# Hymba hybrid layer on eight cores: two rows of x ahead of the branch, and the attention gate's weights behind the prefix

## The chip, the cores and the metric

The kernel runs on all 8 cores of one Trainium2 chip, as one program. The metric is the device time of the slowest core in microseconds (us). The cores don't exchange data. Each of the four batches is given to a pair of cores: the even core computes the first 34 chunks of 128 positions, the odd core the last 30.

## The reference

One layer: a root-mean-square norm, one input projection to eight column groups, sliding-window attention with sinks, retention (a linear recurrence over chunks of 128), a gate for each, an output projection, the residual, and a final norm.

```
h = rmsnorm(x, norm_g[l])
proj = jnp.einsum('bsd,de->bse', h, w_in[l])
aq, ak, av, az, rq, rk, rv, rz = jnp.split(proj, cuts, axis=-1)
a = sliding_window_attention(aq, ak, av, att_sinks[l]) * jax.nn.silu(az)
r = retention(rq, rk, rv, ret_gn_g[l]) * jax.nn.silu(rz)
mix = jnp.concatenate([a, r], axis=-1)
x = x + jnp.einsum('bse,ed->bsd', mix, w_out[l])
return rmsnorm(x, final_g)
```

(Reshapes are left out.) BATCH is 4, SEQ 8192, D_MODEL 1024; the columns are aq 512, ak 128, av 128, az 512, rq 256, rk 256, rv 512, rz 512. az and rz are the columns of the attention's and the retention's gate. Retention's state at a chunk is the decayed sum over all chunks before it, which is why an odd core has to do something with the 34 chunks ahead of its own.

## The kernel before, in words

Both kinds of core run from one program: a branch on the core's number (`by_core`, L1549) leads each engine to the even plan (`NP=0`, `NM=34`) or to the odd plan (`NP=34`, `NM=30`). The odd plan's code stands behind the even plan's. Ahead of the branch SyncE (SP) issues only five transfers (L1573 to L1578): chunk 0 of x, two small tables, and the two pieces of the weights "wk".

**The prefix** (odd cores): for the 34 chunks ahead of its own a core computes only the retention's state. Iteration c of the loop has on PE: `T(c + 2)`, the transposes of chunk c+2 (L506); `K(c)`, its key projection (L520); `G(c - 3)`, which sums key times row in four PSUM banks (L549). A chunk's rows are first cast to bf16, by POOL (L1440), every fourth one by ACT (L914), from chunk 33 on by DVE; ACT squares every row for the norm (`sqx`, L905). DVE evicts the transposes (L1127) and rotates the keys of two chunks at a time (`rot_pre`, L1138 to L1145), with tables that POOL makes (`tables`, L1449 to L1464) from `cs_pre`. Behind `tables(0)` POOL clears some buffers (L1514 to L1517) before it casts chunk 4. T(35) is the last transpose: then come the main chunks' first projections, and in `G_out`, `GTs` and `GF` (L576) the prefix's sum is turned into the state.

**Loads.** All transfers are issued by SP, in one fixed order. x lies in 7 slots (`xs`): chunk c's load waits until chunk c-7 has been squared and cast. The weights come in 30 pieces of 512 KB, each staged in float32 and then cast to bf16, rv's by DVE and the others by ACT (`cast_w`, L891; two instructions for a piece of az, rz or aq). The order of an odd core is wk 0, 1; rv, akv, rq and aq mixed as pieces 2 to 13; az as 14 to 17; rz as 18 to 21; wo (the output projection) as 22 to 29. The function `cast_at` gives the prefix iteration c in which piece i is cast, and the load is issued five iterations ahead (`cast_at(P, done["w"]) - 5 <= c`). A piece is staged in a slot that an earlier piece must have left: `load_w` waits for that piece's cast. Of wo, pieces 22, 24, 25 and 26 take the slots of pieces 16 (az), 17 (az), 18 and 19 (rz).

**The main loop**, 30 steps on an odd core, has all projections, attention and retention of a chunk. In front of its first step, ACT has a fixed list: `sq_k(-1)`, `aq(0)`, two `G_out`, `sq_k(0)`, the casts of rz 0 and 1, `ev_rv(0)`, the eviction of half of GT (L1011). In step 0 follow `exp_sink` (L952, waits for DVE's L1203), a square, the two exponentials (L959), `aq(1)`, `sq_k(1)`, the cast of rz 2 (piece 20), `ev_rv(1)`, rz 3 (piece 21), `state_bf(-1)` (L966) and two tanh (L936). PE's `P_az(0)` and `P_rz(0)` (L520) need all of az and all of rz.

```
for c in range(NP):
    x_upto(c + 6)
    while done["w"] < EARLY + 4 and cast_at(P, done["w"]) - 5 <= c:
        w_upto(done["w"] + 1)
```

Of the kernel before, what the change touches and what calls it, by code (L numbers as in the profile page):

```python
# [17 lines left out]
D = 1024  # L18
NCORES = 8
SEQ = 8192  # L20
CH = 128
# [63 lines left out]
EARLY = 14  # L85
# [18 lines left out]
def build_program(plans):  # L104
# [6 lines left out]
    def dram(name, shape, dt, kind="ExternalInput"):  # L111
        return nc.dram_tensor(name, list(shape), dt, kind=kind).ap()

    x_d = dram("x_all", [NTOT * CH, D], F32)
# [17 lines left out]
    def slots(name, n, shape, dt):  # L132
        return [sb(f"{name}{i}", shape, dt) for i in range(n)]
# [23 lines left out]
    xs = slots("xs", NX, [128, DE], F32)  # L157
# [53 lines left out]
    def sem(name):  # L211
        return es.enter_context(nc.semaphore(name))
# [6 lines left out]
    q_x = [sem(f"q_x{i}") for i in range(NX)]  # L219
# [36 lines left out]
    def wslot(i):  # L256

        return i % 8 if i < LATE else WO_SLOTS[i - LATE]
# [63 lines left out]

    def cast_at(P, i):

        return (i - 1) * (P.NP - 6) // (EARLY - 2) if i < EARLY else P.NP - 4 + i - EARLY

    def y_of(P, m):

# [21 lines left out]
    def sp_program(e, P):  # L350
# [25 lines left out]
        def load_tb(m):  # L376
            if m >= NM:
                return
            k = m % NTB
            if m < NTB:  # L380
                if NP and k:
                    e.wait_ge(v_rotw, NP // 2)
            else:
                e.wait_ge(v_rotw, NP // 2 + m - NTB + 1)
            e.dma_start(out=tb[TB_ORDER[k]], in_=tab_d[m * CH:(m + 1) * CH, :]).then_inc(q_tb[k], 16)

        def load_sinks():
            for t, d in ((gn_col[:, 0:4], gn_d), (sinks[:, :], snk_d)):
                e.dma_start(out=t, in_=d[:, :]).then_inc(q_sink, 16)

        def load_consts():
            for t, d in ((causal[:, :], cz_d), (cdtab[:, :], cd_d), (masks[:, :], msk_d)):
                e.dma_start(out=t, in_=d[:, :]).then_inc(q_const, 16)

        def load_fg():
            e.dma_start(out=fg_rep[:, :], in_=fg_d[:, :]).then_inc(q_fg, 16)
# [29 lines left out]
            e.dma_start(out=out_d[m * CH:(m + 1) * CH, :], in_=yy[m % 2][:, 0:D]).then_inc(q_out[m % 2], 16)  # L426

        NW = len(P.order)
        done = {"w": 2, "x": 1}

        def w_upto(n):
            while done["w"] < min(n, NW):
                load_w(done["w"])
                done["w"] += 1

        def x_upto(n):
            while done["x"] < min(n, NP + NM):
                load_x(done["x"])
                done["x"] += 1

        if NP:
            x_upto(2)
            e.dma_start(out=gate_all[:, 0:1024], in_=cs_d[:, 0:1024]).then_inc(q_cs[0], 16)
            e.dma_start(out=dkt[:, 0:NP * 4], in_=dk_d[:, 0:NP * 4]).then_inc(q_dk, 16)
            x_upto(5)
            for c in range(NP):
                x_upto(c + 6)
                while done["w"] < EARLY + 4 and cast_at(P, done["w"]) - 5 <= c:
                    w_upto(done["w"] + 1)
                if c == 4:  # L450
                    e.dma_start(out=gate_all[:, 1024:NP * 64], in_=cs_d[:, 1024:NP * 64]).then_inc(q_cs[1], 16)
                if c == NP - 5:
                    load_tb(0)
                    load_sinks()
            x_upto(NP + 3)
            w_upto(EARLY + 4)
            load_consts()
            w_upto(LATE)
            load_fg()
            load_tb(1)  # L460
        else:
            w_upto(4)
            x_upto(2)
            w_upto(7)
            load_sinks()
            w_upto(10)
            load_tb(0)
            x_upto(3)
            w_upto(EARLY)
            load_tb(1)  # L470
            w_upto(EARLY + 4)
            load_consts()
            w_upto(LATE)
            load_fg()
# [390 lines left out]
    def act_program(e, P):  # L865
# [3 lines left out]
        def cast_w(upto):  # L869

            while at["i"] < min(upto, len(P.order)):
                i = at["i"]
                at["i"] += 1
                g, part = P.order[i]
                if caster(g, part) != "a":
                    continue
                e.wait_ge(q_w[wslot(i)], wnth(i))
                if i == 0:
                    e.wait_ge(v_gs, 1)
                if g == "wo":  # L880
                    wait_home(e, P, part)
                    if part == 4:
                        e.wait_ge(v_gnc, 2)
                blocks = cast_dst(g, part)
                n = 1024 // len(blocks)
                for k, (kb, dst) in enumerate(blocks):
                    src = wstage[wslot(i)][:, k * n:(k + 1) * n]
                    if g == "wo":
                        t = e.activation(out=dst, in_=src, func=AF.Copy, scale=gn_col[:, kb:kb + 1])
                    else:  # L890
                        t = e.activation(out=dst, in_=src, func=AF.Copy, scale=g_col[:, kb:kb + 1])  # L891
                t.then_inc(a_w, 1)
# [98 lines left out]
        if NP:  # L991
            sqx(0)
            cast_w(2)
            sqx(1)
            sqx(2)
            for c in range(NP):
                rows(c + 3)
                if c + 3 < NP + 2:
                    sqx(c + 3)
                for i in range(2, EARLY + 4):  # L1000
                    if cast_at(P, i) == c:
                        cast_w(i + 1)
            sq_k(-1)
            aq(0)
            G_out(0)
            G_out(1)
            sq_k(0)
            cast_w(EARLY + 6)
            ev_rv(0)
            e.wait_ge(p_GT, 1)  # L1010
            e.activation(out=GT[:, 0:1024], in_=bank[BK_GT[0]].bitcast(BF16)[:, 0:1024], func=AF.Copy).then_inc(a_G, 1)  # L1011
        else:
            sqx(0)
            cast_w(4)
            sqx(1)
            cast_w(7)
            aq(0)
            cast_w(10)
            sq_k(0)
            cast_w(EARLY)  # L1020
# [524 lines left out]
    def by_core(e, program):  # L1545
        if len(plans) == 1:
            program(e, plans[0])
            return
        with e.If((e.partition_id() & 1) == 0):  # L1549
            program(e, plans[0])  # L1550
        with e.Else():
            program(e, plans[1])
# [17 lines left out]
    @block.sync  # L1570
    def _(e):

        e.dma_start(out=xs[0][:, 0:D], in_=x_d[0:CH, :]).then_inc(q_x[0], 16)  # L1573
        e.dma_start(out=g_col[:, :], in_=g_d[:, :]).then_inc(q_g, 16)
        e.dma_start(out=ident_bf[:, :], in_=idb_d[:, :]).then_inc(q_ident, 16)
        for i in range(2):
            r = PIECE0["wk"] + i
            e.dma_start(out=wstage[i][:], in_=w_d[r * 128:(r + 1) * 128, :]).then_inc(q_w[i], 16)  # L1578
        by_core(e, sp_program)

    es.close()
# [145 lines left out]
```

## Time and profile before

| | |
|---|---|
| time, median of 3 runs | 598.3 us (597.08 to 600.33) |
| the profiled execution | 595.77 us |
| its span on the slowest core (5) | 593.8 us |
| odd cores (34 prefix and 30 main chunks) | 592.7 to 593.8 us |
| even cores (34 main chunks) | 584.1 to 585.1 us |
| PE busy, core 5 | 547.1 us, 92% of the span |
| DVE busy, core 5 | 470.7 us, 79% |
| ACT and POOL busy, core 5 | 330.0 and 212.8 us |
| one main step in the steady state | about 15.3 us |

The span is what the trace covers, from the first to the last instruction; the profiled execution took 2.0 us more than it. Its time lies 2.5 us under the median of the other runs. On an odd core the first 20 us are the branch and the first loads, the prefix runs to about 113 us, the main loop from about 125 us to the end.

### The profile page before, as it was taken

Reading aid. Unit: us, or ns where it says so; the run is one execution under the profiler, and the core shown is the slowest. Engines: PE = TensorE matmul, PEld = TensorE weight load, DVE = VectorE, ACT = ScalarE, POOL = GpSimd, SP = SyncE. Lnnn points to the kernel's source line nnn. Section 1 sums busy time; section 2 is a strip of 40 time slices with the busy share of each in tenths; the row PEclk is TensorE's granted clock in tenths of the full one; section 3 lists DMA queues with packets and bytes.
Section 4 is the critical chain, followed back from the end, with each engine's and each line's share of the span. In section 5 each row is a group of like instructions: output and inputs, shape, how many; then the busy total and the mean of one; then the engine's idle time right before and its main releaser. Section 6 shows DMA issues by size and latency. Waiting matters only on the chain.

```text
span 593.8 us, 15400 instructions; the slowest of 8 cores (584.1 to 593.8 us)
## 1 busy us (share of the span) xinstructions
PE 547.1 (92%) x4769; PEld 330.3 (56%) x4769; DVE 470.7 (79%) x951; ACT 330.0 (56%) x586; POOL 212.8 (36%) x273
## 2 busy tenths in 40 slices
PE   0389988889999999999999999999999999999984
PEld 0266665656555555555555555555555555555541
DVE  1198999657788888888888888888888888888786
ACT  3448777276855555555555555555555555555442
POOL 1488876123422222232323333333333333333221
PEclk9989999999999999999999999999999999999999
DMA  3999999458656666555766555875666675664232
GB/s 115 284 327 367 341 382 386 160 130 240 130 137 132 143 143 141 139 140 108 146 138 141 136 136 135 131 140 129 136 144 142 144 144 143 142 143 108 72 72 107
DMA packets 115863, 99.05 MB, mean 167 GB/s; under 512 B 95040, under 2 KB 95424, under 8 KB 115776
## 3 DMA queue, kind: packets, MB, share of 16 engines
q1 hardware_dynamic: 115776, 97.98, 63.6%
q8 instruction: 44, 0.72, 0.5%
q14 instruction: 43, 0.35, 0.2%
HBM read 59.42 MB, written 15.73 MB: 127 GB/s over the span
## 4 chain that ended last, share of the span: by engine, by line
PE 82%; DVE 7%; issue 5%; POOL 2%; SPq 2%; DMA 1%; ACT 1%; DVEq 0%; POOLq 0%; ACTq 0%
PE ps L520 39%; PE ps L714 16%; PE ps L527 12%; PE ps L744 3%; PE ps L670 2%; PE ps L549 2%; PE ps L506 1%; DMA xs<-x_all 1%; PE ps L754 1%; PE ps L684 1%; PE ps L687 1%; PE ps L638 1%; PE ps L698 1%; DVE PT L1145 1%; DVE rotu L1138 1%
## 5 line engine op out<-in xcount | busy, mean ns | idle before, releaser
L520 PE MATMUL ps<-Wa,hT 128*128 128x512 bf16 (+2 forms) x896 | 145.8, 317 | 0.4 <-ACT PT L959 0.4
L1486 POOL TENSOR_TENSOR gns<-gns,neghalf 128x4 f32<-128x4 f32 x30 | 30.6, 1018 | 288.6 <-DVE gns L1215 288.6
L520 PE MATMUL ps<-Wb,hT 128*128 128x512 bf16 x480 | 108.7, 379 | 0.6 <-DVE yy L1290 0.6
L714 PE MATMUL ps<-Wo,mixT 128*128 128x512 bf16 x464 | 104.9, 379 | 0.0
L520 PEld LDWEIGHTS ps<-Wa,hT 128*128 128x128 bf16 x896 | 75.8, 98 | 51.8 <-issue 0.6
L1480 POOL TENSOR_SCALAR_AFFINE_SELECT PT<-PT 128x1024 bf16<-128x1024 bf16 x60 | 78.5, 1330 | 18.3 <-ACT PT L959 18.1
L959 ACT ACTIVATE PT<-ps,negC 128x1024 bf16<-128x1024 f32 x60 | 63.6, 1111 | 27.6 <-PE ps L744 27.6
L936 ACT ACTIVATE gate<-ps 128x512 f32<-128x512 f32 x60 | 35.8, 598 | 73.6 <-PE ps L520 73.5
L905 ACT ACTIVATE junk<-xs 128x1025 bf16<-128x1025 f32 x64 | 67.4, 1053 | 16.6 <-DMA xs<-x_all 15.5
L520 PEld LDWEIGHTS ps<-Wb,hT 128*128 128x128 bf16 x480 | 45.7, 98 | 50.4 <-issue 1.1
L714 PEld LDWEIGHTS ps<-Wo,mixT 128*128 128x128 bf16 x464 | 44.2, 98 | 47.9
L527 PEld LDWEIGHTS ps<-hT,Wb 128*128 128x128 bf16 x960 | 53.7, 98 | 12.2 <-issue 12.1
L527 PE MATMUL ps<-hT,Wb 128*128 128x128 bf16 x960 | 58.8, 219 | 0.0
L1173 DVE CAST kT<-ps 128x128 bf16<-128x128 f32 x31 | 9.0, 292 | 52.3 <-ACT sqk L921 52.3
L930 ACT ACTIVATE rv<-ps 128x512 bf16<-128x512 f32 x30 | 17.9, 598 | 49.8 <-PE ps L520 49.8
L1209 DVE SCALAR_TENSOR_TENSOR gate<-gate,ps 128x512 f32<-128x512 f32 x60 | 41.0, 684 | 5.2 <-ACT gate L936 5.2
L1290 DVE TENSOR_TENSOR yy<-ps,xs 128x512 f32<-128x512 f32 x58 | 39.6, 683 | 0.0
L1299 DVE SCALAR_TENSOR_TENSOR yy<-yy,stat,fg_rep_s 128x1024 f32<-128x1024 f32 x29 | 37.0, 1275 | 0.0
L1138 DVE TENSOR_TENSOR rotu<-ps,tb 128x512 f32<-128x512 f32 x47 | 32.0, 682 | 1.7 <-PE ps L520 1.7
L1120 DVE TENSOR_SCALAR hh<-xs,stat 128x1024 bf16<-128x1024 f32 x28 | 31.0, 1108 | 1.8 <-POOL stat L1431 1.8
L1140 DVE TENSOR_TENSOR rotw<-ps,tb 128x512 f32<-128x512 f32 x47 | 31.9, 680 | 0.0
L980 ACT ACTIVATE junk<-yy 128x1025 bf16<-128x1025 f32 x29 | 30.7, 1059 | 0.0
(135 smaller groups left out, 898.6 us busy)
## 6 DMA issues: line engine op xcount, KB each, us to landing
xs<-x_all SPq DMA_DIRECT2D x64, 512.0 KB, 10.5
out<-yy SPq DMA_DIRECT2D x29, 512.0 KB, 3.1
wstage<-w_all SPq DMA_DIRECT2D x18, 512.0 KB, 9.4
tb<-tabs SPq DMA_DIRECT2D x30, 256.0 KB, 4.8
Wo<-w_all SPq DMA_DIRECT2D x10, 512.0 KB, 13.2
yy<-w_all SPq DMA_DIRECT2D x2, 512.0 KB, 5.5
gate<-cs_pre SPq DMA_DIRECT2D x1, 576.0 KB, 17.9
gate<-cs_pre SPq DMA_DIRECT2D x1, 512.0 KB, 6.5
```

Source lines behind the costliest of these rows:

```text
L520: t = e.matmul(dst, lhsT=hT3[h][:, kb * 128:(kb + 1) * 128], rhs=W[:, kb, w0:w0 + n], start=(kb == 0), stop=(kb == 7))
L527: t = e.matmul(dst, lhsT=W[:, kb, w0:w0 + 128], rhs=hT3[h][:, kb * 128:(kb + 1) * 128], start=(kb == 0), stop=(kb == 7))
L714: t = e.matmul(bank[(BK_O0, BK_O1)[half]], lhsT=mixT[m % 2][:, kb * 128:(kb + 1) * 128], rhs=Wo[:, kb, half * 512:(half + 1) * 512], start ...
L905: e.activation(out=junk[0][:, 0:D + 1], in_=xs[c % NX][:, 0:D + 1], func=AF.Square, accum_out=to).then_inc(a_sqx, 1)
L936: e.activation(out=gate[m % 2][:, gi * 512:(gi + 1) * 512], in_=bank[(BK_AZ, BK_RZ)[gi]], func=AF.Tanh, scale=0.5).then_inc(a_tanh, 1)
L959: e.activation(out=PT[m % 2][blk][:], in_=pair[(BK_PV, BK_SC1)[blk]], func=AF.Exp, bias=negC[m % 2][:, 0:1], scale=ATT_SCALE).then_inc(a_e ...
L1138: e.tensor_tensor(out=u, in0=src, in1=cC.unsqueeze(2).to_broadcast([128, 8, 2, 32]), op=ALU.mult).then_inc(v_rotu, 1)
L1140: e.tensor_tensor(out=w, in0=src, in1=cS.unsqueeze(2).to_broadcast([128, 8, 2, 32]), op=ALU.mult).then_inc(v_rotw, 1)
L1209: e.scalar_tensor_tensor(out=g_, in0=g_, scalar=1.0, in1=bank[(BK_AZ, BK_RZ)[gi]], op0=ALU.add, op1=ALU.mult).then_inc((v_az, v_rz)[gi], 1)
L1290: e.tensor_tensor(out=y_of(P, m)[:, half * 512:(half + 1) * 512], in0=bank[(BK_O0, BK_O1)[half]], in1=xs[c % NX][:, half * 512:(half + 1) ...
L1299: e.scalar_tensor_tensor(out=y_of(P, m)[:, hs], in0=y_of(P, m)[:, hs], scalar=stat2[m % 2][:, 2:3], in1=fg_rep[:, hs], op0=ALU.mult, op1=A ...
L1480: e.affine_select(out=PT[m % 2][blk][:], in_=PT[m % 2][blk][:], pattern=[[0, 8], [-sgn, 128]], compare_op=op, fill=0.0, base=0, channel_mu ...
```

## The change

Three places change together.

First, SP issues chunks 1 and 2 of x ahead of the branch, one behind each piece of wk. Both plans get this; `done["x"]` starts at 3, so the plans don't load them again.

Second, in the prefix, `cast_at` spreads only pieces 2 to 13 over the iterations, and over 30 in place of 28 of them. The pieces come at iterations 2, 5, 7, 10, 12, 15, 17, 20, 22, 25, 27, 30, where they were at 2, 4, 7, 9, 11, 14, 16, 18, 21, 23, 25, 28.

Third, az (pieces 14 to 17), which was loaded in the loop and cast in iterations 30 to 33, is loaded behind the loop's last rows, and cast in the list ahead of step 0: az 0 and 1 where rz 0 and 1 stood, az 2 and 3 behind the eviction of GT. The casts of rz 0 and 1 move to step 0, in front of rz 2.

```
@@ cast_at
-        return (i - 1) * (P.NP - 6) // (EARLY - 2) if i < EARLY else P.NP - 4 + i - EARLY
+        return (i - 1) * (P.NP - 4) // (EARLY - 2)
@@ sp_program
-        done = {"w": 2, "x": 1}
+        done = {"w": 2, "x": 3}
...
-                while done["w"] < EARLY + 4 and cast_at(P, done["w"]) - 5 <= c:
+                while done["w"] < EARLY and cast_at(P, done["w"]) - 5 <= c:
                     w_upto(done["w"] + 1)
@@ act_program
-                for i in range(2, EARLY + 4):
+                for i in range(2, EARLY):
                     if cast_at(P, i) == c:
                         cast_w(i + 1)
...
             sq_k(0)
-            cast_w(EARLY + 6)
+            cast_w(EARLY + 2)
             ev_rv(0)
             e.wait_ge(p_GT, 1)
             e.activation(out=GT[:, 0:1024], in_=bank[BK_GT[0]].bitcast(BF16)[:, 0:1024], func=AF.Copy).then_inc(a_G, 1)
+            cast_w(EARLY + 4)
@@ the sync block, ahead of by_core
             e.dma_start(out=wstage[i][:], in_=w_d[r * 128:(r + 1) * 128, :]).then_inc(q_w[i], 16)
+            c = i + 1
+            e.dma_start(out=xs[c][:, 0:D], in_=x_d[c * CH:(c + 1) * CH, :]).then_inc(q_x[c], 16)
```

How the instructions stand on SP ahead of the branch, before (x_all is x in memory, xs its slots, w_all the weights, wstage a staging slot):

```order
L1573 DMA xs<-x_all 128x1024
L1574 DMA g_col_s<-g_col 128x8
L1575 DMA ident_bf_s<-ident_bf 128x128
L1578 DMA wstage<-w_all 128x1024 x2
L1549 TENSOR_LOAD partition_id_ptr
L1549 TENSOR_LOAD partition_id
```

and of the change:

```order
L1576 DMA ident_bf_s<-ident_bf 128x128
L1579 DMA wstage<-w_all 128x1024
L1581 DMA xs<-x_all 128x1024
L1579 DMA wstage<-w_all 128x1024
L1581 DMA xs<-x_all 128x1024
L1550 TENSOR_LOAD partition_id_ptr
L1550 TENSOR_LOAD partition_id
```

Two loads of 512 KB now stand between wk and the read of the core's number. In the odd plan SP's first rows were, before (gate is where cs_pre, the prefix's rotation tables, is put; Wo is a staging slot in the area of the output weights):

```order
L374 DMA xs<-x_all 128x1024
L443 DMA gate<-cs_pre 128x1024
L444 DMA dkt<-dk_pre 128x136
L374 DMA xs<-x_all 128x1024 x4
L362 DMA wstage<-w_all 128x1024 x2
L374 DMA xs<-x_all 128x1024 x2
L362 DMA Wo<-w_all 128x1024
L374 DMA xs<-x_all 128x1024 x2
L362 DMA Wo<-w_all 128x1024
L451 DMA gate<-cs_pre 128x1152
L374 DMA xs<-x_all 128x1024 x2
```

and of the change:

```order
L443 DMA gate<-cs_pre 128x1024
L444 DMA dkt<-dk_pre 128x136
L374 DMA xs<-x_all 128x1024 x3
L362 DMA wstage<-w_all 128x1024 x2
L374 DMA xs<-x_all 128x1024 x2
L362 DMA Wo<-w_all 128x1024
L374 DMA xs<-x_all 128x1024 x2
L451 DMA gate<-cs_pre 128x1152
L374 DMA xs<-x_all 128x1024
L362 DMA Wo<-w_all 128x1024
L374 DMA xs<-x_all 128x1024 x2
```

The tables come first now, and piece 5 has moved behind chunk 10. On ACT, the list ahead of step 0 and step 0's first rows, before, from `sq_k(0)` (yy holds G and GT here; L891 is a cast of weights):

```order
L921 ACTIVATE sqk<-ps 128x128
L891 ACTIVATE Wb<-wstage,g_col_s 128x512 x4
L930 ACTIVATE rv<-ps 128x512
L1011 ACTIVATE yy<-ps 128x1024
L952 ACTIVATE esk<-sinks,negC 128x8
L905 ACTIVATE junk,stat<-xs 128x1025
L959 ACTIVATE PT_0<-ps,negC 128x1024
L959 ACTIVATE PT_1<-ps,negC 128x1024
L925 ACTIVATE aqT<-ps 128x512
L926 ACTIVATE sqq<-ps 128x512
L921 ACTIVATE sqk<-ps 128x128
L891 ACTIVATE Wb<-Wo,g_col_s 128x512 x2
```

and of the change:

```order
L891 ACTIVATE Wb<-Wo,g_col_s 128x512 x4
L930 ACTIVATE rv<-ps 128x512
L1011 ACTIVATE yy<-ps 128x1024
L891 ACTIVATE Wb<-wstage,g_col_s 128x512 x4
L952 ACTIVATE esk<-sinks,negC 128x8
L905 ACTIVATE junk,stat<-xs 128x1025
L959 ACTIVATE PT_0<-ps,negC 128x1024
L959 ACTIVATE PT_1<-ps,negC 128x1024
L925 ACTIVATE aqT<-ps 128x512
L926 ACTIVATE sqq<-ps 128x512
L921 ACTIVATE sqk<-ps 128x128
L891 ACTIVATE Wb<-wstage,g_col_s 128x512 x4
```

Four cast instructions have come in between GT and `exp_sink`, and four more in front of rz 2, whose two follow the last row shown.

## Rows read from the trace of the kernel before

**Rows 1.** The page's first line, and its row on the loads of x.

```profile
span 593.8 us, 15400 instructions; the slowest of 8 cores (584.1 to 593.8 us)
...
xs<-x_all SPq DMA_DIRECT2D x64, 512.0 KB, 10.5
```

**Rows 2.** Cores: span and mean granted clock.

```profile
core 5: 593.8 us, clock 0.995
core 6: 585.1 us, clock 0.976
```

**Rows 3.** Windows, core 5: length, busy by engine, clock, DMA share, GB/s.

```profile
9.00:14.00 5.00, 1.01 (x8) 0.78 (x8) 1.51 (x2) 3.81 (x7) 1.45 (x11) 1.00 0.08 10
...
20.00:30.00 10.00, 5.31 (x40) 4.26 (x40) 2.81 (x5) 5.73 (x11) 6.20 (x18) 1.00 0.96 328
...
60.00:70.00 10.00, 8.91 (x81) 6.61 (x82) 9.58 (x17) 8.73 (x17) 8.28 (x13) 1.00 1.00 352
```

**Rows 4.** Timeline of SP, core 5 (start, length, line, op).

```profile
2.46 0.90 SPq L1578 DMA_DIRECT2D wstage<-w_all  x2
...
14.46 0.33 SPq L374 DMA_DIRECT2D xs<-x_all  x1
...
98.00 0.84 SPq L362 DMA_DIRECT2D wstage<-w_all  x2
```

**Rows 5.** The branch, line 1549, core 5 (durations in ns, first and last start).

```profile
L1549 POOLq COMPARE_BRANCH  x1: 45/45/45, 3.4 to 3.4; - x1
...
L1549 SPq COMPARE_BRANCH  x1: 45/45/45, 9.3 to 9.3; - x1
```

**Rows 6.** Timeline of POOL, core 5, with idle time before and its releaser.

```profile
9.84 0.10 POOL L1493 MEMSET neghalf<- 128x8 f32 x1 [9.14 <-issue]
...
19.07 1.04 POOL L1440 CAST hh<-xs 128x1024 bf16<-128x1024 f32 x1 [7.77 <-DMA xs<-x_all]
...
23.50 1.04 POOL L1440 CAST PT<-xs 128x1024 bf16<-128x1024 f32 x1 [3.39 <-DMA xs<-x_all]
...
29.91 1.04 POOL L1440 CAST mixT<-xs 128x1024 bf16<-128x1024 f32 x1
...
50.73 1.04 POOL L1440 CAST mix<-xs 128x1024 bf16<-128x1024 f32 x1 [0.23 <-DMA xs<-x_all]
```

**Rows 7.** Timeline of PE, core 5: T(13), T(35), P_az(0) with P_rz(0).

```profile
53.19 0.61 PE L506 MATMUL ps<-ident_bf_s,mix 128*128 128x128 bf16 x8
...
110.84 0.61 PE L506 MATMUL ps<-ident_bf_s,PT 128*128 128x128 bf16 x8 [0.98 <-DVE PT L1120]
...
135.43 3.62 PE L520 MATMUL ps<-Wb,hT 128*128 128x512 bf16 x16
```

**Rows 8.** Timelines of core 3: SP's first load behind the branch; T(13), T(35).

```profile
11.68 0.33 SPq L374 DMA_DIRECT2D xs<-x_all  x1
...
52.63 0.61 PE L506 MATMUL ps<-ident_bf_s,mix 128*128 128x128 bf16 x8
...
110.29 0.61 PE L506 MATMUL ps<-ident_bf_s,PT 128*128 128x128 bf16 x8 [0.98 <-DVE PT L1120]
```

**Rows 9.** Timeline of ACT, core 5: chunk 10's square, then around step 0.

```profile
44.88 1.06 ACT L905 ACTIVATE junk<-xs 128x1025 bf16<-128x1025 f32 x1 [3.61 <-DMA xs<-x_all]
...
121.55 2.55 ACT L891 ACTIVATE Wb<-wstage,g_col_s 128x512 bf16<-128x512 f32 x4
...
124.48 1.01 ACT L1011 ACTIVATE yy<-ps 128x1024 bf16<-128x1024 bf16 x1
127.31 0.30 ACT L952 ACTIVATE esk<-sinks,negC 128x8 f32<-128x8 f32 x1 [1.82 <-DVE negC L1203]
...
131.67 1.35 ACT L891 ACTIVATE Wb<-Wo,g_col_s 128x512 bf16<-128x512 f32 x2
...
136.86 0.42 ACT L966 ACTIVATE Sbfp<-Sst 128x256 bf16<-128x256 f32 x1 [1.54 <-DVE Sst L1280]
...
139.15 0.60 ACT L936 ACTIVATE gate<-ps 128x512 f32<-128x512 f32 x1 [1.13 <-PE ps L520]
```

More of the change, by code:

```diff
@@ L323, in cast_at @@
     def cast_at(P, i):
-        return (i - 1) * (P.NP - 6) // (EARLY - 2) if i < EARLY else P.NP - 4 + i - EARLY
+        return (i - 1) * (P.NP - 4) // (EARLY - 2)
     def y_of(P, m):
@@ L428, in sp_program @@
         NW = len(P.order)
-        done = {"w": 2, "x": 1}
+        done = {"w": 2, "x": 3}
         def w_upto(n):
@@ L447, in sp_program @@
                 x_upto(c + 6)
-                while done["w"] < EARLY + 4 and cast_at(P, done["w"]) - 5 <= c:
+                while done["w"] < EARLY and cast_at(P, done["w"]) - 5 <= c:
                     w_upto(done["w"] + 1)
@@ L999, in act_program @@
                     sqx(c + 3)
-                for i in range(2, EARLY + 4):
+                for i in range(2, EARLY):
                     if cast_at(P, i) == c:
@@ L1007, in act_program @@
             sq_k(0)
-            cast_w(EARLY + 6)
+            cast_w(EARLY + 2)
             ev_rv(0)
@@ L1011, in act_program @@
             e.activation(out=GT[:, 0:1024], in_=bank[BK_GT[0]].bitcast(BF16)[:, 0:1024], func=AF.Copy).then_inc(a_G, 1)
+            cast_w(EARLY + 4)
         else:
@@ L1578, in _ @@
             e.dma_start(out=wstage[i][:], in_=w_d[r * 128:(r + 1) * 128, :]).then_inc(q_w[i], 16)
+            c = i + 1
+            e.dma_start(out=xs[c][:, 0:D], in_=x_d[c * CH:(c + 1) * CH, :]).then_inc(q_x[c], 16)
         by_core(e, sp_program)
```

## The prediction

> **What bounds the kernel now.** I read the spans of the cores first, then the page. The page's first line gives the slowest core's span, 593.8 us [rows 1]; the cores show that it is an odd one, and that the even ones end 8.7 us sooner (585.1 for the slowest of them) [rows 2]. So only odd cores count until something costs the even ones 8.7 us. The profiled execution took 595.77 us, its span and 2.0 us around it; the median of the runs is 598.3. I make the sum as a difference and take it off both.
>
> Next the start of core 5. SP issues wk at 2.46 and its first load behind the branch at 14.46 [rows 4]. In between, from 9 to 14 us, the DMA engines moved 10 GB/s at a busy share of 0.08; from 20 to 30 they moved 328 GB/s at 0.96 [rows 3] (in a window's row the five busy times are PE, PE's weight load, DVE, ACT and POOL, and the last three numbers are clock, DMA share and GB/s). POOL is ready at 9.84, casts chunk 0, and then idles 7.77 us for chunk 1 and 3.39 us for chunk 2 [rows 6]. These are the waits the change is aimed at. They are not the only ones: behind chunk 2 POOL still has tables and buffers to clear until it casts chunk 4 at 29.91 [rows 6].
>
> Then what is late after that. ACT waited 3.61 us for chunk 10, which landed at 44.88 [rows 9], and POOL 0.23 us for chunk 13 at 50.73 [rows 6]. So the loads set the pace to about 50 us. From there it is DVE, busy 9.58 of 10 us between 60 and 70, where PE is at 8.91 [rows 3]. T(13) starts at 53.19 and T(35) at 110.84 on core 5, 57.65 us apart [rows 7]; on core 3 it is 52.63 and 110.29, 57.66 us [rows 8]. The second half of the prefix has a length of its own, and a gain at T(13) should be found at T(35).
>
> **The change part by part.**
>
> *Two rows ahead of the branch.* 2 x 512 KB are 1.05 MB. At 328 GB/s that is 3.2 us by which the stream behind the branch is shorter; the DMA engines have the room for it ahead of the branch.
>
> Against it: SP reads the core's number later. Two issues at 0.45 us (0.90 for two [rows 4]) are 0.9 us. The fetch of the odd plan's code can become slower too: it took SP 5.1 us from its compare at 9.3 to 14.46, with the DMA engines nearly idle, and POOL 6.4 us from 3.4 to 9.84, beside traffic [rows 3 to 6]. So a fetch beside traffic is 0 to 1.3 us dearer; I take 0.6 and have SP 1.5 us late. How much of it reaches the rows? The two cores give one end: core 3's SP was behind the branch at 11.68, 2.78 us ahead of core 5, and at T(13) only 0.56 us of that was left [rows 4, 7, 8], a fifth: the cores that start late catch up, as if they shared a rate. The other end is all of it. I take a third, 0.5 us, near the measured end. So chunk 13 lands 3.2 - 0.5 = 2.7 us earlier. Had the fifth held for the 3.2 us too, the gain would be nearly nothing; that is a rival below.
>
> T(13) can gain more than its row does: it started at 53.19, 1.4 us after chunk 13's cast had ended (50.73 + 1.04) [rows 6, 7]. I count 1.2 us of that as slack, and the rest as the hand-over between the engines; so the row allows 3.9 us. Chunk 4, behind the tables and the clearing, is no limit: cs_pre now comes first in the stream. I take 3.3 us for T(13), between the landing alone (2.7) and landing with slack (3.9), and the same for T(35). DVE's work in the prefix is the same in amount, its rv casts only stand one or two iterations later; I cost that at nothing, and it is worth 0.5 us either way, since DVE is what is full there.
>
> The Trainium skill, in Runtime: NRT & Kernel Launch, section Instruction fetch mechanics, says that a taken branch to code outside the window forces a DMA fetch before the engine can go on. The trace agrees in this, that POOL stood 6.4 us; by that rule the two rows lie in the fetch's way. DMA: Bandwidth & Descriptors, section Queues, rings and completion order, says that an engine takes turns between its queues packet by packet, by which the fetch would not stand behind the whole 1.05 MB. The first would raise the lateness above 1.5 us, the second leave it near 0.9.
>
> *Pieces 2 to 13 spread over two iterations more.* Piece 5's load goes behind chunk 10's, so chunk 10 has another 0.52 MB less ahead of it (1.6 us at 328 GB/s). By chunk 11 that is gone. It takes the peak off the wait for chunk 10 (3.61 us [rows 9]); I count nothing further.
>
> *az's loads behind the last rows.* 2.1 MB leave the late prefix, where DVE is the bound: nothing. They are issued behind chunk 38, about where rz's stood, at 98.0 [rows 4], and with the gain before that some us earlier; their cast comes at 121.55 [rows 9], and a load of x lands after 10.5 us at the median [rows 1]. With a cover of over 10 us, nothing.
>
> *az's casts out of the loop.* Four pieces less for ACT in the last four iterations, where DVE and PE set the pace: nothing.
>
> *The casts ahead of step 0.* az 0 and 1 take the 2.55 us of rz 0 and 1 at 121.55: no change. az 2 and 3 come behind GT, which ended at 125.49: four instructions, 2.55 us [rows 9], to 128.0. `exp_sink` started at 127.31 after idling 1.82 us for DVE [rows 9], so it starts at 127.9, 0.6 us late. Queued behind it are a square, both exponentials and `aq(1)`; PE waits for the first exponential before its projection of step 1, so the 0.6 us is on the path.
>
> rz 0 and 1 now come in front of rz 2, which was cast from 131.67 [rows 9]. With the 0.6: three pieces from 132.3 to 136.1, `ev_rv(1)` to 136.6, rz 3 to 137.9. PE's P_az(0) and P_rz(0) run from 135.43 [rows 7], the second half from about 137.2, or 137.8 with the 0.6: its wait for rz 3 is 0 to 0.2 us. The first idle of 1.54 us ahead of `state_bf` [rows 9] is filled, and so is part of the 1.13 us ahead of the second tanh. I take 0.7 us for all of the hand-over. SP waits for the casts of rz 0 and 1 (to about 134.9) with the loads of wo, and behind these stands the transposing load of step 2's rows; it waits for P_rz(0) too, which ends at 139.05 (135.43 + 3.62 [rows 7]), so 4 us of cover remain.
>
> *Even cores.* They wait for weights at their start; chunk 2 is 0.52 MB more ahead of these, 1.6 us of their 8.7.
>
> **The sum:** -3.3 + 0.7 = -2.6 us. The profiled execution of 595.8 would become 593.2, the median of 598.3 becomes 595.7, 0.43% less. Half a percent (3.0 us) is about what a measurement of this kernel tells from no change.
>
> **The rivals.**
>
> 1. *The slack is used in full, and the branch is hardly later* (0.9 us, a fifth of it). T(35) gains 3.9 to 4.5 us, less 0.6: -3.3 to -3.9, 594.4 to 595.0. For it: DMA was idle from 9 to 14. Against: DVE has no slack to let T(13)'s gain through unchanged.
>
> 2. *The lead is lost again.* Core 3's head start of 2.78 us was worth 0.55 at T(35) [rows 7, 8]. If the 3.2 us fare alike, 0.6 is left, and 0.7 is paid: +0.1, 598.4. Against it: the head start moved the time of bytes, the change takes bytes out, on all cores at once.
>
> 3. *Slower: the branch eats it.* If reads and fetches run beside the traffic, SP's lateness is 0.9 + 1.3 and as much again for the reads of the number, some 3.5 us, and if all of it counts, the 3.2 us are gone: +0.3 +0.7 = +1.0, 599.3. Beyond 2.5 us of lateness that counts in full, the change is slower than before. To pass 0.5% it has to be 5.5 us. This is the mechanism of the rule on taken branches in the Trainium skill's Runtime: NRT & Kernel Launch.
>
> 4. *ACT's backlog grows*: rz 3 comes later than 137.9 and P_rz(0), the state and the first tanh pile up. Each 1 us of it costs 1 us; with 1.5 us more the sum is -1.1, 597.2.
>
> **How the numbers follow.** The forecast (-1.6 to -3.2) has 0.45, rival 1 0.25, rival 2 0.12, rival 3 0.10, rival 4 0.08. Faster by over 0.5%: rival 1 and a sixth of the forecast's cases, 0.35. Slower by over 0.5%: only rival 3 with more lateness than its price, or a start worse than any row shows, 0.10. Within: 0.55. The range from 593.3 (rival 1 and a us of the runs' own spread, which is 3.3 us in all) to 599.3 (rival 3).
>
> **What would show it.** Right: chunks 1 and 2 cast by POOL without the 7.77 and 3.39 us; SP behind the branch 1 to 2 us later than before; T(13) near 50, T(35) near 107.5, their distance still 57.7; `exp_sink` without idle time before it. Wrong: a T(13) that is earlier while T(35) is not, a first load behind 17 us, or a P_rz(0) with a wait for ACT over 0.5 us.

## The result, and the profile after

The changed kernel takes 600.7 us (median of 8 runs, 599.47 to 602.63) where the kernel before takes 597.4 (8 runs): a ratio of 1.0049 with an interval of 1.0030 to 1.0069. It is slower by half a percent, 3.3 us, where 2.6 us less was forecast, and it lies above the range's end of 599.3. In some executions of this program the cores of one die run at a lower granted clock; every ratio here leaves these out, while the medians are over all runs.

Three cores of the changed kernel:

```profile
core 5: 595.4 us, clock 0.998
core 6: 589.4 us, clock 0.989
core 7: 598.4 us, clock 0.992
```

These answer to [rows 1, 2]. The even cores (588.4 to 589.4 us) end some 4 us later than before, and among the odd ones core 7 stands out by 2 us or more, with a lower clock (before, all four had 0.995 or more).

Core 5 from 9 to 14 us (length, busy of PE, weight load, DVE, ACT, POOL, clock, DMA share, GB/s), against [rows 3]:

```profile
9.00:14.00 5.00, 0.00 (x0) 0.00 (x0) 0.53 (x1) 4.08 (x7) 2.49 (x12) 1.00 0.63 206
```

The hole from 9 to 14 us is filled, as meant: 206 GB/s where it was 10. SP's first load behind the branch, and POOL's casts of chunks 1, 2, 4 and 13 (core 5), against [rows 4, 6]:

```profile
13.55 0.33 SPq L443 DMA_DIRECT2D gate<-cs_pre  x1
```

```profile
11.20 1.04 POOL L1441 CAST hh<-xs 128x1024 bf16<-128x1024 f32 x1 [0.56 <-DMA xs<-x_all]
15.75 1.04 POOL L1441 CAST PT<-xs 128x1024 bf16<-128x1024 f32 x1 [3.51 <-DMA xs<-x_all]
...
25.16 1.04 POOL L1441 CAST mixT<-xs 128x1024 bf16<-128x1024 f32 x1
...
50.08 1.09 POOL L1441 CAST mix<-xs 128x1024 bf16<-128x1024 f32 x1 [2.19 <-DMA xs<-x_all]
```

Chunk 1 is cast 7.9 us earlier, chunk 2 7.8 us earlier though it still waits 3.51 us for its load, chunk 4 4.8 us earlier, and chunk 13 only 0.65 us earlier, now behind a wait of 2.19 us. The lead is made and then lost on the way. PE, core 5: T(13), T(14), T(35), and P_az(0) with P_rz(0), against [rows 7]:

```profile
51.42 0.61 PE L506 MATMUL ps<-ident_bf_s,mix 128*128 128x128 bf16 x8 [0.57 <-POOL mix L1441]
...
55.32 0.61 PE L506 MATMUL ps<-ident_bf_s,mix 128*128 128x128 bf16 x8 [1.55 <-POOL mix L1441]
...
111.57 0.61 PE L506 MATMUL ps<-ident_bf_s,PT 128*128 128x128 bf16 x8 [1.06 <-DVE PT L1121]
...
136.69 3.91 PE L520 MATMUL ps<-Wb,hT 128*128 128x512 bf16 x16
```

T(13) is 1.8 us earlier than before, T(35) 0.7 us later. From T(13) to T(35) it is 60.15 us instead of 57.65, and 60.2 on cores 1 and 3; on core 7 it is 63.7. The hand-over behind it went nearly as worked out (ACT, core 5; az 2 and 3, then `exp_sink` without idle time), against [rows 9]:

```profile
126.12 2.56 ACT L891 ACTIVATE Wb<-wstage,g_col_s 128x512 bf16<-128x512 f32 x4
128.57 0.30 ACT L952 ACTIVATE esk<-sinks,negC 128x8 f32<-128x8 f32 x1
```

From norm_k(0) to norm_k(1) (the matmuls of L562 that give a chunk's key norms) PE takes 14.28 us where it took 13.46 (+0.8), and from norm_k(1) to the end of the span it is about 454.9 us in both kernels. P_az(0) and P_rz(0) together take 3.91 us where they took 3.62, on all four odd cores: ACT's cast of rz 3 ends at 138.43, when the second half is due to start, so PE seems to stand 0.3 us for it, though the profile names no such wait. So the whole difference lies ahead of step 1, and its large term lies between T(13) and T(35). What PE waited for there, from 50 to 112 us on core 5, after and then before (sum, times, longest):

```profile
PE ps L506 <- DVE hT L1128: 4.8, 3, 2.0
PE ps L506 <- POOL mix L1441: 2.1, 2, 1.6
PE ps L506 <- DVE hh L1107: 1.4, 1, 1.4
PE ps L549 <- DVE PT L1146: 1.4, 2, 0.8
PE ps L506 <- DVE PT L1121: 1.1, 1, 1.1
```

```profile
PE ps L506 <- DVE hT L1127: 3.0, 2, 1.7
PE ps L549 <- DVE PT L1145: 2.0, 2, 1.4
PE ps L506 <- DVE hh L1106: 1.0, 1, 1.0
PE ps L506 <- DVE PT L1120: 1.0, 1, 1.0
PE ps L506 <- DVE junk L1127: 1.0, 2, 0.6
```

That is 10.8 us against 8.0: 0.7 more for DVE (8.7) and 2.1 more for POOL. POOL's part stands in front of T(13) and T(14), behind the load of chunk 13 for which POOL itself waited 2.19 us. From T(13) to T(14) it is 3.90 us instead of 2.68, which is 1.2 of the 2.5 us by which T(13) to T(35) grew; T(26) to T(35) has 0.8 of them (25.96 for 25.15, on cores 1, 3 and 5), and the rest lies between. This is the stretch in which I had called DVE full and its later casts free.

### The profile page after: what moved, and what is told of

Its sections match the earlier page's. It is cut to its first block, busy times and chain, and to the rows that moved or that the text cites. A ratio compares the mean times of both kernels' runs of the same rounds, so it can differ in the third digit from the quotient of the medians.

```text
span 598.4 us, 15400 instructions; the slowest of 8 cores (588.4 to 598.4 us)
## 1 busy us (share of the span) xinstructions
PE 551.1 (92%) x4769; PEld 331.7 (55%) x4769; DVE 473.2 (79%) x951; ACT 329.9 (55%) x586; POOL 212.9 (36%) x273
## 4 chain that ended last, share of the span: by engine, by line
PE 81%; DVE 6%; DMA 5%; issue 4%; SPq 2%; ACT 2%; DVEq 0%; POOLq 0%; ACTq 0%
PE ps L520 39%; PE ps L714 16%; PE ps L527 11%; DMA xs<-x_all 5%; PE ps L744 3%; PE ps L670 2%; PE ps L549 2%; PE ps L506 1%; PE ps L754 1%; PE ps L684 1%; PE ps L687 1%; PE ps L638 1%; PE ps L698 1%; SPq L1550 1%; DVE PT L1146 1%
## 5 line engine op out<-in xcount | busy, mean ns | idle before, releaser
L520 PE MATMUL ps<-Wa,hT 128*128 128x512 bf16 (+2 forms) x896 | 148.0, 320 | 1.0 <-ACT PT L959 1.0
```

Of the source, the lines that this page charges most:

```text
L520: t = e.matmul(dst, lhsT=hT3[h][:, kb * 128:(kb + 1) * 128], rhs=W[:, kb, w0:w0 + n], start=(kb == 0), stop=(kb == 7))
```

## The experiments

All ratios are to the kernel before, run beside them, with 95% intervals. "T(13) to T(35)" is the mean over the four odd cores of the profiled execution; before it is 57.6 us.

### The three parts apart

`p_only` has the two rows ahead of the branch and nothing else of the change, `a_only` az's loads and casts, `s_only` the spacing, `sa` the spacing with az. The edit of `s_only`:

```diff
-        return (i - 1) * (P.NP - 6) // (EARLY - 2) if i < EARLY else P.NP - 4 + i - EARLY
+        return (i - 1) * (P.NP - 4) // (EARLY - 2) if i < EARLY else P.NP - 4 + i - EARLY
```

> Only the two rows ahead of the branch. Stream theory (the lead of T(12), 2.5 us in the changed kernel, is given back because the eight cores share a rate of loads, and the even cores' weights now compete at 40 to 50 us): T(35) within 0.7 us of before on the odd cores, total -0.5 to +1 us. Spacing theory (the lead is lost because the pieces are cast in other iterations): without the other spacing the lead stays, T(35) 1.5 to 2.5 us earlier than 110.8, total -1.5 to -2.5 us. Both: the even cores are about 4 us longer than before, since chunk 2 stands ahead of their weights.

> Only az's four pieces behind the loop (loads and casts), with the old spacing of pieces 2 to 13. Hand-over theory: T(35) as before, the stretch from norm_k(0) to norm_k(1) 0.8 us longer (13.46 to about 14.3), total +0.8 us. Rival: the loads and casts taken out of the late prefix give something back there, T(35) 0.5 to 1 us earlier, total 0.

> Only the spacing of pieces 2 to 13 over 30 in place of 28 iterations; az stays in the loop, in iterations 30 to 33. Spacing theory: T(35) 1 to 3 us later, total +1 to +3 us. Stream theory: no change, within 0.5 us.

> The change without the two rows ahead of the branch: other spacing and az behind the loop. Spacing theory: +2 to +4 us, slower than the whole change. Stream theory: +0.8 us, the hand-over alone, since nothing in the prefix moves. If it is near +3.3 us, as the whole change is, then the two rows ahead of the branch are worth nothing either way.

| kernel | median us | ratio | T(13) to T(35) |
|---|---|---|---|
| p_only | 596.4 | 0.9975 (0.9950 to 0.9999) | 57.9 |
| a_only | 598.4 | 1.0017 (0.9998 to 1.0036) | 57.8 |
| s_only | 600.7 | 1.0049 (1.0024 to 1.0074) | 60.2 |
| sa | 601.0 | 1.0061 (1.0040 to 1.0082) | 61.4 |

The three parts add up (-0.25, +0.17 and +0.49 make +0.41%; measured +0.49). The spacing, which I had costed at nothing, is the largest term. In `p_only` the time is down by 1.3 us, but in its profiled execution T(35) is not earlier (110.6, mean of the odd cores, for 110.3). az's part, which has the hand-over in it, costs 1.0 us where I said 0.7.

### Which casts: VectorE's or ScalarE's

The spacing moves the eight half casts of rv on VectorE, and the loads and eight casts on ScalarE. `rv_only` moves the first alone, `s_rvold` all the others.

```diff
-                for i in rv_at:
+                for i, at in zip(rv_at, ((2, 3), (10, 11), (17, 18), (25, 26))):
                     for k in range(2):
-                        if cast_at(P, i) + k == c:
+                        if at[k] == c:
```

> The kernel before, with one thing of the change: VectorE's eight half casts of rv stand in iterations 2, 3, 10, 11, 17, 18, 25, 26 instead of 2, 3, 9, 10, 16, 17, 23, 24; every load and every cast of ScalarE stays where it was. Theory A (what the spacing costs is the place of VectorE's casts: two of them move from the stretch that waits for loads, before T(13), into the one that VectorE bounds, and the last pair ends nearer to T(35)): slower like the spacing as a whole, T(13) to T(35) 60.0 to 60.4 us, T(30) behind an idle time of 2.0 us, median +2.5 to +3 us (600.2 to 600.7). Theory B (the loads or ScalarE's casts of the other eight pieces, which come at other iterations among the rows, cost it): 57.7 us from T(13) to T(35), median as before, 597.7.

> The spacing as a whole, but VectorE's casts of rv at their old iterations 2, 3, 9, 10, 16, 17, 23, 24; loads and ScalarE's casts at the new ones. Theory A: as before, 597.5 to 598, T(13) to T(35) 57.7 us. Theory B: 600.5, T(13) to T(35) 60 us.

`rv_only`: 599.8 us, 1.0064 (1.0042 to 1.0086), T(13) to T(35) 59.6 to 61.7. `s_rvold`: 598.5 us, 1.0034 (1.0014 to 1.0054), 58.4 to 59.1. VectorE's casts alone make the kernel as slow as the spacing does, so theory A (the place of VectorE's casts) holds for the large term. But the rest of the spacing isn't free, as theory A had it: 1.2 us more from T(13) to T(35). The two don't add up: 0.64 and 0.34% alone, 0.49% together, so how the spacing's cost divides between them is open. Most of the 1.2 us is one place. DVE's last operations of a rotation in `s_rvold`, core 1, POOL's tables beside them, and PE's T(33):

```profile
102.24 0.87 DVE L1144 TENSOR_TENSOR PT<-rotu,rotw 128x256 bf16<-128x256 f32 x1
103.03 0.83 DVE L1145 TENSOR_TENSOR PT<-rotw,rotu 128x256 bf16<-128x256 f32 x1
```

```profile
102.21 1.37 POOL L1464 TENSOR_TENSOR tb<-gate,dk 128x256 f32<-128x256 f32 x2
```

```profile
105.37 0.61 PE L506 MATMUL ps<-ident_bf_s,hh 128*128 128x128 bf16 x8 [1.79 <-DVE hh L1106]
```

and the same rotation before, with POOL's tables at 103.38, behind it:

```profile
102.41 0.42 DVE L1144 TENSOR_TENSOR PT<-rotu,rotw 128x256 bf16<-128x256 f32 x1
102.75 0.42 DVE L1145 TENSOR_TENSOR PT<-rotw,rotu 128x256 bf16<-128x256 f32 x1
```

Beside POOL's operation the two take 0.86 us longer, and PE's wait for T(33) grows from 1.04 to 1.79. `act13` moved only ScalarE's last cast of the loop to see whether that sets it off:

```diff
-                    if cast_at(P, i) == c:
+                    if (30 if i == 13 else cast_at(P, i)) == c:
```

> The kernel before with only ScalarE's cast of the fourteenth piece moved, from iteration 28 to 30. With the spacing but VectorE's casts at their old places TensorE idled 1.79 us in front of T(33), where it had idled 1.04: GpSimd's last tables ran from 102.21, beside VectorE's two last operations of a rotation, which took 0.87 and 0.83 us for 0.42 each. If the late cast does that (ScalarE's squares come earlier, and GpSimd's tables with them): 1.4 to 1.8 us in front of T(33) here and T(35) up to 0.75 us later, median +0.3 to +0.8 us. If it comes from the other pieces: 1.04 us and no change.

It is 1.79 us in front of T(33) on all four odd cores, and 58.9 from T(13) to T(35); the median is 598.5, the ratio 1.0009 (0.9985 to 1.0033). The mechanism is there in the trace; its 0.75 us can't be told from nothing in the time.

### Which pair

> The kernel before with one pair of VectorE's half casts moved, that of the second rv piece, from iterations 9 and 10 to 10 and 11. If a cast that leaves the load-bound stretch is paid for in the other (theory A), the idle times in front of T(16) come to 1.5 us or more where before had 0.3 and 1.4 around T(14) to T(16), T(26) is 0.4 to 1.5 us later, T(35) too: median +0.5 to +1.5 us over before. If only the last pair matters: no change.

> The kernel before with only the last pair moved, from iterations 23 and 24 to 25 and 26. Theory A: T(26) as before, an idle time of 2.0 us in front of T(30), TensorE's granted clock at 0.72 to 0.76 between 98 and 104 in some or all odd cores, and T(35) 0.8 us later, since VectorE's idle time in iterations 23 to 25 is not given back: median +0.8 us. If the granted clock counted in full: +1.7 us more. If the last pair costs nothing: 0.

`rv_p5` (second pair from iterations 9, 10 to 10, 11): 598.3 us, 1.0010 (0.9990 to 1.0031). `rv_p11` (last pair from 23, 24 to 25, 26): 599.0 us, 1.0038 (1.0011 to 1.0065). Only the last pair is clear of no change, but the two intervals overlap, so which is the larger isn't shown. `rv_p5` missed one part of what was expected: T(26) and T(35) are 0.2 us later on average, not 0.4 to 1.5. In `rv_p11`, T(26) to T(35) takes 26.4 to 26.5 us on every odd core, where it took 25.15; that is 1.3 us more, where 0.8 was expected. In the changed kernel this stretch has 0.8 of the 2.5 us. The third pair (16, 17 to 17, 18) wasn't moved alone. What DVE does in front of T(30) is seen in the changed kernel, core 5:

```profile
88.58 0.69 DVE L1128 COPY junk<-ps 128x1024 bf16<-128x1024 bf16 x1 [0.42 <-PE ps L506]
89.96 0.69 DVE L1139 TENSOR_TENSOR rotu<-ps,tb 128x512 f32<-128x512 f32 x1 [0.69 <-PE ps L520]
...
91.97 1.25 DVE L1146 TENSOR_TENSOR PT<-rotw,rotu 128x256 bf16<-128x256 f32 x1
93.15 0.67 DVE L1086 TENSOR_REDUCE vmean<-wstage 128x4 f32<-128x512 f32 x1
...
95.67 0.69 DVE L1128 COPY hT<-ps 128x1024 bf16<-128x1024 bf16 x1 [0.24 <-DVE Wa L1091]
```

```profile
96.51 0.61 PE L506 MATMUL ps<-ident_bf_s,mix 128*128 128x128 bf16 x8 [2.00 <-DVE hT L1128]
```

and before, core 5, the first half cast of the pair and PE's T(28):

```profile
88.02 0.67 DVE L1085 TENSOR_REDUCE vmean<-wstage 128x4 f32<-128x512 f32 x1
```

```profile
91.48 0.61 PE L506 MATMUL ps<-ident_bf_s,mixT 128*128 128x128 bf16 x8 [1.26 <-DVE hT L1127]
```

DVE idles 1.1 us for PE at 88.6 and 90: it has caught up and can't run further ahead, since the eviction of a chunk's transposes waits for them. (The transposes of two chunks can stand in PSUM at a time, so PE can't start a chunk before the one two ahead of it is evicted.) Then the first half cast comes on top of a rotation, in an odd iteration, and PE stands for 2.0 us. Before, the cast at 88.02 came on top of a rotation too, but without idle time of DVE in front of it, and PE stood 1.26 and then 0.63 us. So the extra half casts are the same work, and the idle time around them is not. A second cause stands beside it: the two last operations of the rotation, of which the one at 91.97 is shown, run beside POOL's and take 0.69 and 1.25 us; before they took 0.99 and 0.41, 0.5 us less in sum. No run parts the two. In `rv_p11` the wait in front of T(30) is 2.0 us on all four odd cores as well.

A second thing is seen behind such a stop. `rv_p11`, cores 1 and 3, from T(30) on:

```profile
97.56 0.69 PE L506 MATMUL ps<-ident_bf_s,mix 128*128 128x128 bf16 x8 [2.01 <-DVE hT L1127]
98.04 1.91 PE L520 MATMUL ps<-Wa,hT 128*128 128x256 bf16 x8
...
103.59 0.61 PE L506 MATMUL ps<-ident_bf_s,hh 128*128 128x128 bf16 x8
```

```profile
98.28 0.61 PE L506 MATMUL ps<-ident_bf_s,mix 128*128 128x128 bf16 x8 [2.00 <-DVE hT L1127]
...
103.45 1.02 PE L549 MATMUL ps<-PT 128*128 128x512 bf16 x4 [1.30 <-DVE PT L1145]
104.31 0.61 PE L506 MATMUL ps<-ident_bf_s,hh 128*128 128x128 bf16 x8
```

On core 1 the projection behind the idle time takes 1.91 us instead of 1.04 (the granted clock is 0.72 over 98 to 104, a mean of the 2.4 GHz level and the one of 1.2), on core 3 it doesn't. Yet both reach T(32) 6.03 us after T(30): where the clock stays high, PE waits 1.30 us for DVE instead. There the clock costs nothing. It does where PE has no such wait behind it: `rv_p5`, core 1, at T(16):

```profile
62.99 1.01 PE L506 MATMUL ps<-ident_bf_s,hh 128*128 128x128 bf16 x8 [2.02 <-DVE hT L1127]
63.80 1.91 PE L520 MATMUL ps<-Wa,hT 128*128 128x256 bf16 x8
...
66.44 0.61 PE L506 MATMUL ps<-ident_bf_s,hh 128*128 128x128 bf16 x8
```

T(16) to T(17) is 3.45 us instead of 2.18. Of the 20 odd cores in the five profiled runs with the second pair moved, four show it at T(16) (the changed kernel's core 7, `sa`'s core 3, `rv_p5`'s 1 and 3), and none of the others, though cores 5 and 7 of `sa` and core 7 of `s_only` idled 2.02 us there; in all three kernels one of them is the slowest core. Core 7 of the changed kernel, from 62 to 68 us:

```profile
62.00:68.00 6.00, 5.59 (x38) 3.67 (x39) 4.53 (x8) 1.47 (x2) 3.47 (x6) 0.72 1.02 312
```

Since the slowest of four odd cores makes the time, a loss that falls on one core in five still shows in it.

### Better places

If the place of a half cast decides, better ones must gain. `after_rvold` is the changed kernel with VectorE's casts at their old places. `p_even` and `p_even4` are the two rows with one half cast at a time, in even iterations, where no rotation stands: 2, 4, 8, 10, 16, 18, 22, 24 and 2, 4, 8, 10, 16, 20, 24, 28. `even4` has only the latter, without the rows, and `after_even4` puts them into the changed kernel.

```diff
+                for i, at in zip(rv_at, ((2, 4), (8, 10), (16, 20), (24, 28))):
```

> The changed kernel with VectorE's casts of rv back at iterations 2, 3, 9, 10, 16, 17, 23, 24, all else as changed. By the parts timed so far the two rows give -1.4 us and az's part costs +1.0: theory A 597.3, ratio 0.999, T(13) to T(35) near 58 and T(35) near 109.5 to 111. Theory B: 600.7 as the changed kernel.

> The kernel before with chunks 1 and 2 ahead of the branch, and the half casts of rv one at a time in even iterations only, 2, 4, 8, 10, 16, 18, 22, 24 (the rotations stand in the odd ones), loads and ScalarE's casts as before. Theory A with two buffers between TensorE and VectorE: a half cast of some 2.4 us beside one eviction alone is caught up before the next, one beside eviction and rotation isn't; so T(13) to T(35) 55 to 56.5 us instead of 57.7, median 594.5 to 595.5, ratio 0.995 to 0.997 of the kernel before. If only the sum of VectorE's work counts: 57.7 us and 596.4, as the two rows alone. If the idle time is the loads': the same 596.4.

> Chunks 1 and 2 ahead of the branch, and the half casts of rv in iterations 2, 4, 8, 10, 16, 20, 24, 28: the last four are four iterations apart instead of two. Between two casts VectorE gains 0.4 us per iteration on TensorE, so that more of each half of 2.4 us is caught up: T(13) to T(35) 54.5 to 55.5 us (56.2 with 16, 18, 22, 24), median 593.5 to 594.5. If VectorE, not the pairs, is what is short, or the half in iteration 28 is too near to the end: 56 us or more, 594.7 or above.

> The kernel before with nothing but the half casts of rv in iterations 2, 4, 8, 10, 16, 20, 24, 28. Theory A, in which T(13) to T(35) gets shorter by 2 to 3 us whatever stands ahead of it: 594.5 to 595.5. If the gain needs the two rows: 597.2.

> The changed kernel with the half casts of rv in iterations 2, 4, 8, 10, 16, 20, 24, 28. Their place was worth 3 us beside the two rows (596.4 to 593.4), and az's part costs 1.0: 594.4 to 595.5, ratio 0.995 to 0.997 of before, 5 to 6 us below the changed kernel. If the spacing of the loads costs by itself: 597 or more.

| kernel | median us | ratio | T(13) to T(35) |
|---|---|---|---|
| after_rvold | 597.6 | 1.0017 (1.0003 to 1.0031) | 59.0 |
| p_even | 594.7 | 0.9969 (0.9957 to 0.9981) | 56.1 |
| p_even4 | 593.4 | 0.9940 (0.9919 to 0.9961) | 54.9 |
| even4 | 593.8 | 0.9936 (0.9913 to 0.9958) | 54.7 |
| after_even4 | 595.6 | 0.9961 (0.9948 to 0.9974) | 56.3 |

The places of eight half casts are worth 1.3% between `rv_only` (1.0064) and `even4` (0.9936), which differ in nothing else, and 0.9% within the changed kernel (1.0049 to 0.9961), with no work added or removed. What PE still waits for in `even4`, core 5, from 50 to 112 us:

```profile
PE ps L506 <- DVE hh L1106: 2.7, 1, 2.7
PE ps L549 <- DVE PT L1145: 1.1, 3, 0.6
PE ps L506 <- DVE PT L1120: 1.0, 1, 1.0
```

4.8 us of 8.0, and the waits for transposes (hT) are gone. The 2.7 us in front of T(33), where DVE makes its own rows, is what is left. The changed kernel with VectorE's casts at their old places (`after_rvold`) has 1.0017 left of 1.0049: in it, too, these casts are the larger part. In cores 1 and 3 of `after_rvold` the wait of 1.59 us for POOL in front of T(14) is still there, so that part of the changed kernel's loss isn't theirs. Two misses: `after_rvold` was to be 597.3 at a ratio of 0.999 and is 1.0017; and the two rows bring nothing beside the good places (`p_even4` and `even4` are within each other's intervals).

### Where the lead of the two rows goes

In `p_only` T(4) comes 2.7 us earlier (27.2 us, mean of the odd cores, for 29.9), and T(13) not at all (52.8 and 52.8). The windows from 40 to 50 us of cores 4 and 5, before and then in `p_only` (last number GB/s):

```profile
40.00:50.00 10.00, 7.88 (x65) 5.92 (x67) 8.76 (x19) 6.32 (x12) 1.66 (x2) 0.83 0.78 248
```

```profile
40.00:50.00 10.00, 8.93 (x80) 6.05 (x78) 8.82 (x15) 6.18 (x12) 7.46 (x11) 1.00 1.00 355
```

```profile
40.00:50.00 10.00, 7.31 (x55) 5.09 (x53) 7.38 (x16) 2.74 (x5) 1.32 (x2) 0.70 0.95 286
```

```profile
40.00:50.00 10.00, 9.05 (x80) 6.34 (x80) 9.02 (x16) 5.89 (x11) 6.01 (x10) 1.00 0.99 307
```

The even core moves 38 GB/s more and the odd one 48 less; over all eight cores the sum is 2382 and 2396 GB/s. The even cores are later with their weights: on core 0 SP's first load behind the branch is at 12.26 in `p_only` and was at 8.41. `p_hold` makes the even cores wait with az and rz:

```diff
             load_tb(1)
+            e.wait_ge(p_nk, 1)
             w_upto(EARLY + 4)
```

> Chunks 1 and 2 ahead of the branch, and in the even cores' plan SyncE waits for TensorE's norm_k(0) (39.0 us before, 42.3 with the two rows) before it loads az and rz, which were issued from 31 and 34.6. If the lead of the two rows is lost between 40 and 50 to the even cores' loads, which share one rate with the odd ones': odd cores move more than 312 GB/s each in 35 to 50, T(13) 1 to 2.5 us earlier than with the two rows alone (50.3 to 51.8), median 595.0 to 595.8 (0.9955 to 0.997). If it is lost within the odd core: T(13) at 52.8, median 596.4, as without the hold. The even cores can end 3 to 4 us later than their 588, which still is ahead of the odd ones.

> The same hold beside the two rows and the half casts of rv in iterations 2, 4, 8, 10, 16, 20, 24, 28. If the even cores' loads take the lead: 0.5 to 2 us below the 593.4 measured without the hold, unless the even cores (586 to 588 and 3 to 4 more) come to be the slowest, which would cap it near 592. Otherwise 593.4.

`p_hold`: T(13) at 50.7 us, 2.1 earlier than in `p_only`, and T(35) at 109.2, 1.4 earlier. From 40 to 50 us, cores 4 and 5:

```profile
40.00:50.00 10.00, 7.31 (x61) 5.32 (x60) 7.60 (x16) 3.73 (x8) 1.66 (x2) 0.76 0.70 180
```

```profile
40.00:50.00 10.00, 10.00 (x92) 7.18 (x90) 9.16 (x16) 8.31 (x16) 8.62 (x13) 1.00 1.03 378
```

So the lead was lost to the even cores' loads, and comes back when they stand aside. It was not lost at the branch: in `p_hold` SP's first load behind it is at 14.8 to 17.3 us on the odd cores, later than in `p_only` on three of the four, and T(13) is earlier on all four. It isn't a gain in time: the even cores now end at 593.3 to 594.4 and are the slowest, and the kernel takes 596.7 us (ratio 0.9983, 0.9967 to 0.9999) where 595.0 to 595.8 was expected, and `p_even4_hold` is held at 596.8 (0.9981, 0.9966 to 0.9995) where I had expected 592 to 593.4. The hold costs the even cores 5 to 6 us, more than the 3 to 4 I had allowed.

## Why the prediction was wrong, step by step

- *"DVE's work in the prefix is the same in amount, its rv casts only stand one or two iterations later; I cost that at nothing, and it is worth 0.5 us either way."* This is the step that failed. T(13) to T(35) grew by 2.5 us on three cores and by 6.3 on core 7. In the kernel before, the new places of VectorE's casts alone cost 0.64% (`rv_only`), no less than the spacing as a whole (0.49%, `s_only`); in the changed kernel, the old places take off 0.32% (`after_rvold`), and better ones 0.88% (`after_even4`). Not all of the 2.5 us is theirs: 1.2 lie between T(13) and T(14), where PE waits for POOL behind a late load. I had named DVE as what is full there, and then counted its busy time instead of asking when it idles. The 9.58 us of 10 [rows 3] are an average over iterations in which it catches up and iterations in which it falls behind.
- *"I take 3.3 us for T(13) ... and the same for T(35)."* Mis-sized: with all parts T(13) gained 1.2 us on average (52.8 to 51.5), with the two rows alone nothing. The landings of the first chunks did gain (chunk 1 7.9 us, chunk 4 4.8 us on core 5), but the loads of even and odd cores draw on a shared rate. Rival 2 had this part of the outcome with another reason; its reason against itself ("on all cores at once") was the flaw, since the even cores' turn came to fall on the odd ones'.
- *"A gain at T(13) should be found at T(35)", their distance still 57.7.* Wrong for the change, since the distance holds only as long as DVE's casts keep their places. It held within 0.3 us for `a_only` and `p_only`; in `p_hold`, where T(13) did come 2.1 us earlier, the distance is 58.5, so 0.9 of a real lead are lost again (against 57.6 before).
- *The branch, 1.5 us late on SP.* On core 5 SP was 0.9 us earlier, on core 3 2.2 later; over the odd cores 13.8 instead of 12.7, so 1.1. In `p_only` it is 14.6, so 1.9. But the fetch, which I had made up to 1.3 us dearer beside traffic, is not: from SP's compare to its first load the odd cores take 4.1 us on average in the changed kernel (3.5 to 4.6) and took 4.3 before (3.6 to 5.2). What grew is what stands ahead of the compare, the two issues and the two reads of the core's number. The even cores, which I had given only 1.6 us, are 3.9 us later with their first load (core 0: 12.32, for 8.41) and 4 at the end. SP's compare on core 0, before and in the changed kernel (its first start is the branch):

```profile
L1549 SPq COMPARE_BRANCH  x2: 46/48/49, 8.3 to 581.1; - x2
```

```profile
L1550 SPq COMPARE_BRANCH  x2: 46/48/49, 12.2 to 585.8; - x2
```

The load follows 0.1 us behind it in both. The reads of the number take 7.7 us there where they took 4.7, and the issues 1.0 more. The Trainium skill, Runtime: NRT & Kernel Launch, Instruction fetch mechanics, says that a taken branch to code outside the window has to fetch it before the engine goes on. These rows agree, in that the odd cores stand about 4 us behind the compare and the even ones do not; and the traffic did not lengthen that.

- *az's loads and casts out of the loop: nothing.* Not contradicted: `a_only` keeps 57.8 from T(13) to T(35).
- *The hand-over, 0.7 us.* 0.8 in the trace, `exp_sink` without idle time as said, and P_az(0) with P_rz(0) 0.3 us longer, where a wait of 0 to 0.2 us for rz 3 was allowed. The part as a whole is +1.0 us, with an interval that reaches to zero.
- *Pieces spread over two iterations more: the peak of the wait for chunk 10 goes, nothing further.* ScalarE's side of it brings POOL's tables beside a rotation and 0.75 us in front of T(33) in the trace (`s_rvold`, `act13`); the prediction has no term for it.

The sum would have been -1.2 at T(13), +2.5 for the way to T(35), and +0.8: slower by 2 us on three odd cores, and by about 6 on core 7, where PE waits longer in front of T(16) and the clock falls behind it. The spans have +1.6 to +3.1 us on the three and +5.7 on core 7, the medians +3.3. Rival 3's price of 599.3 came nearest to the time, but by luck: its mechanism, a branch that eats the lead, is not what the rows show. What stays open is how much of the two rows' 1.3 us (`p_only`, an interval that ends at 0.9999) is real, and why the clock fell on some cores at T(16) and not on others with the same idle time (core 5 of `rv_only` idled 1.78 us there and kept it, and three others 2.02). Open is also how the 2.5 us divide between VectorE's casts and POOL's late cast of chunk 14, and what made the load of chunk 13 late in the changed kernel, as the hold was tried with neither the spacing nor az's part.

## What to carry to other kernels

Where an engine is nearly full and feeds another through two buffers, the place of each extra piece of its work is a cost of its own: put it one at a time, where nothing else stacks, and at even distances (the runs here tried these together, and don't say what each is worth), and count the idle time of both engines, not the busy time. A shift that looks neutral because the work is the same should be given a row-by-row reading around each place, before and after. And where cores with different programs share their memory's rate, a lead won by all of them at the start can be taken back when one group's loads fall on another's.

## What the runs showed of the hardware

- The load rate of an odd core depends on what the even cores load: core 5 gets 355 GB/s beside core 4's 248, 307 beside 286, and 378 beside 180, in the same ten microseconds of three kernels. The Trainium skill, HBM Reference, Specifications (TRN2), says that two cores of a domain share its bandwidth; these rows agree that it is shared, but as all even cores changed together, they don't tell the neighbour from the others. An even core and the odd one behind it have 584 to 609 GB/s in sum from 40 to 50 us in the two kernels without the hold. That is no fixed total: cores 4 and 5 have 684 in the kernel before from 50 to 60 us.
- VectorE's tensor-tensor operation with both inputs in SBUF takes 0.42 us alone and 0.83 to 0.87 beside a GpSimd one in `s_rvold`, and 1.25 beside a GpSimd cast in the changed kernel, while the one that reads PSUM and SBUF keeps 0.68 to 0.69. The Trainium skill, SBUF — State Buffer, section SBUF: two separate sides, says that an operation with two SBUF inputs contends with a GpSimd one that reads SBUF, which these rows bear out.
- TensorE's clock fell behind a single idle time of 1.7 to 2.0 us on some cores, and at the same place on others not. It cost up to 1.7 us at T(16), where TensorE had no wait behind it, and nothing at T(30) of `rv_p11`, where it had.
